# Differential attention and a convolution branch on eight cores: zigzag blocks, and the depthwise convolution by 16 phases

**Profiler page.** The page is one execution under the profiler, slowest core; times in us unless marked ns, Lnnn a source line. Parts: engine busy times, 40 slices in busy tenths (PEclk is TensorE's granted clock), DMA queues, the critical chain, the costliest instruction groups (busy, mean ns, idle before and its releaser), DMA issues.

```text
span 1696.2 us, 42670 instructions; the slowest of 8 cores (1685.8 to 1696.2 us)
## 1 busy us (share of the span) xinstructions
PE 1608.3 (95%) x15584; PEld 1021.3 (60%) x15584; DVE 925.1 (55%) x2435; ACT 768.7 (45%) x973; POOL 460.1 (27%) x965
## 2 busy tenths in 40 slices
PE   4899986998999999999999999999999999999997
PEld 2566664466777777777777777766544444444443
DVE  1768364454664756656556565566453572571625
ACT  1112122765666666666666666677430220220210
POOL 2124265633343434334334343321100000000000
PEclk9999998999999999999999999999999999999999
DMA  9764686032424424245234111192546446446441
GB/s 136 131 149 120 120 159 100 10 61 42 68 46 70 89 37 79 46 70 80 45 53 72 21 36 21 24 191 61 196 149 177 178 169 197 174 150 174 176 173 73
DMA packets 154219, 174.70 MB, mean 103 GB/s; under 512 B 120224, under 2 KB 131872, under 8 KB 145184
## 3 DMA queue, kind: packets, MB, share of 16 engines
q1 hardware_dynamic: 131520, 109.34, 24.2%
q0 software_dynamic: 22496, 62.63, 19.8%
HBM read 179.00 MB, written 34.60 MB: 126 GB/s over the span
## 4 chain that ended last, share of the span: by engine, by line
PE 86%; DMA 5%; DVE 3%; issue 3%; ACT 1%; POOL 1%; DVEq 0%; ACTq 0%; SPq 0%; POOLq 0%
PE P L840 15%; PE P L890 13%; PE P L978 13%; PE P L1009 11%; PE P L869 8%; PE P L849 7%; PE P L744 6%; PE P L811 3%; PE P L908 2%; PE P L759 2%; DMA ud<-ust 2%; PE P L998 2%; DMA xh<-xhT 2%; ACT PT L1125 1%; DMA KQ<-kq 1%
## 5 line engine op out<-in xcount | busy, mean ns | idle before, releaser
L1125 ACT ACTIVATE PT<-P 128x1024 bf16<-128x1024 f32 (+1 forms) x576 | 531.0, 974 | 244.3 <-PE P L869 243.0
L890 PE MATMUL P<-VX,PT 128*128 128x129 bf16 x4352 | 309.5, 221 | 11.2 <-DVE PT L1410 5.6
L890 PEld LDWEIGHTS P<-VX,PT 128*128 128x128 bf16 x4352 | 280.5, 98 | 47.8 <-issue 16.3
L840 PE MATMUL P<-wqkv,xo_bf 128*128 128x384 bf16 x1024 | 198.7, 330 | 4.5 <-DVE rb L1404 4.5
L869 PE MATMUL P<-KQ 64*128 64x128 bf16 x4352 | 182.6, 218 | 13.6 <-issue 6.9
L1400 DVE CAST VX<-P 128x128 bf16<-128x128 f32 x224 | 65.1, 291 | 225.7 <-PE P L840 223.4
L612 POOL TENSOR_TENSOR kq<-ra,rb 128x128 bf16<-128x128 f32 (+1 forms) x256 | 111.2, 435 | 255.8 <-DVE rb L1404 240.8
L840 PE MATMUL P<-wqkv,xn 128*128 128x256 bf16 x1024 | 146.2, 280 | 18.2 <-DVE rb L1404 11.4
L869 PEld LDWEIGHTS P<-KQ 64*128 64x128 bf16 x4352 | 128.0, 94 | 50.5 <-issue 18.0
L744 PE MATMUL P<-xo_bf,wgl 128*128 128x512 bf16 x512 | 115.9, 385 | 21.5 <-DMA xo_bf<-xoT 19.9
L840 PEld LDWEIGHTS P<-wqkv,xo_bf 128*128 128x128 bf16 x1024 | 92.2, 98 | 66.4 <-issue 7.6
(11 more groups left out here) (139 smaller groups left out, 2203.1 us busy)
## 6 DMA issues: line engine op xcount, KB each, us to landing
W<-wfb SPq DMA_DIRECT2D x26, 1024.0 KB, 5.6
Wb<-wfb SPq DMA_DIRECT2D x26, 1024.0 KB, 5.0
wfb<-w_ff POOLq DMA_DIRECT2D x16, 1024.0 KB, 8.7
Wc<-wfb SPq DMA_DIRECT2D x12, 1024.0 KB, 4.9
xo<-xown POOLq DMA_DIRECT2D x16, 512.0 KB, 4.2
y<-h POOLq DMA_DIRECT2D x16, 512.0 KB, 4.5
wqkv<-w_qkv POOLq DMA_DIRECT2D x8, 768.0 KB, 8.5
ud<-ust SPq DMA_DIRECT2D x16, 320.0 KB, 4.6
```

Of the source, the lines that this page charges most:

```text
L840: mm = pe.matmul(P8[:, u.bank, c0:384], block_tokens(k, kk, u.i), k.wqkv[u.h % 2][:, kk, c0:384], start=(kk == 0), stop=(kk == KC - 1))
L890: mm = pe.matmul(P8[:, 4 + b.jj % 2, c * 129:(c + 1) * 129], pt[:, c, i * 128:(i + 1) * 128], k.VX[b.h % 2][:, sl, 0:129], start=(b.first ...
L1125: ac.activation(out=k.PT[b.n % NP][:, :, 0:n], in_=P8[:, 2 * b.buf:2 * b.buf + 2, 0:n], func=AF.Exp, bias=0.0, scale=0.125).then_inc(s["s_ ...
```

**Timings so far.**

| | before |
|---|---|
| time, median of 3 runs | 1692.88 us (1689.97 to 1696.88) |
| span of the profiled execution, slowest of 8 cores | 1696.2 us (the cores: 1685.8 to 1696.2) |
| TensorE busy | 1608.3 us, 95% |
| VectorE busy | 925.1 us, 55% |
| ScalarE busy | 768.7 us, 45% |
| GpSimd busy | 460.1 us, 27% |
| DMA | 174.70 MB in 154,219 packets, 120,224 of them under 512 B |
| chain that ended last | PE 86%, DMA 5%, DVE 3%, issue 3% |

**Task.**

```python
proj = x @ w_in                                   # (4, 4096, 1024) -> q, k, v, glu, gates
q, k, v, glu, gates = split(proj)
att = chunk_causal_diff_attention(rope(q), rope(k), v, lam)      # 8 heads, two softmaxes each
att = rms_norm(att, subln_g) * (1 - lam_init)
ga, gb = split(glu + b_glu)
u = ga * sigmoid(gb)
u = causal_depthwise_conv(u, dw_kernel) + dw_bias                # 31 taps, 1024 channels
u = silu(layer_norm(u, conv_ln_g, conv_ln_b))
conv = u @ w_pw2 + b_pw2
g_att, g_conv = split(sigmoid(gates + b_gate))
mixed = (g_att * att + g_conv * conv) @ w_out
h = layer_norm(ALPHA * x + mixed, ln1_g, ln1_b)
out = layer_norm(ALPHA * h + square(relu(h @ w_ff1)) @ w_ff2, ln2_g, ln2_b)
```

**Modification.** Core `half` of a pair now owns block `2j + (half xor j's parity)`, so that the owned blocks come in neighbouring pairs, and only one of two needs its 32 halo tokens from the input (256 halo tokens instead of 512); the other's halo is copied from the core's own GLU result. The depthwise convolution has 8 channels by 16 phases on the partitions, 3 matmuls for each of 128 channel groups over all tokens (384 matmuls of 128 columns, where there were 640). GLU goes in 40 steps: token pieces 0 and 1 of the first four channel groups ahead of the rest. One LayerNorm over all tokens takes the place of two, the squares move from GpSimd to ScalarE, and the spread of mean and deviation takes 32 matmuls instead of 96. The loads at the start are cut and ordered otherwise. The attention's two last slots are swapped in odd blocks, with a third piece of mask.

```diff
+def make_steps():
+
+    steps = [(c, t) for t in range(2) for c in range(4)]
+    for c in range(4):
+        steps += [(c, HALO), (c, 2), (c, 3)]
+    for c in range(4, KC):
+        steps += [(c, HALO), (c, 0), (c, 1), (c, 2), (c, 3)]
+    return steps
+
+
+STEPS = make_steps()
+CONV_AT = {16: [0], 19: [1], 22: [2], 24: [3], 29: [4], 34: [5], 39: [6]}
+STAT_AT = {19: [0], 22: [1], 24: [2], 27: [3], 32: [4], 37: [5]}
+TAPS_AT = {8: [0], 9: [1], 10: [2], 11: [3], 12: [4], 13: [5], 14: [6], 15: [7], 17: [8, 9], 18: [10], 19: [11],
+           20: [12], 21: [13, 14], 22: [15], 23: [16, 17], 24: [18, 19], 25: [20], 26: [21], 27: [22], 28: [23],
+           30: [24], 31: [25], 32: [26], 33: [27], 35: [28], 36: [29], 37: [30], 38: [31]}
+SQUARE_AT = {18: [0], 21: [1], 24: [2], 26: [3], 31: [4], 36: [5]}
...
-    k.dwl_in = dt("dwl", [128, KC, 320], F32, kind="ExternalInput").ap()
-    k.hv_in = dt("hv", [128, 1], F32, kind="ExternalInput").ap()
-    k.ud = dt("ud", [2, D, 1280], BF16, kind="Internal").ap()
+    k.dwl_in = dt("dwl", [128, KC, 768], F32, kind="ExternalInput").ap()
+    k.hv_in = dt("hv", [128, 2], F32, kind="ExternalInput").ap()
+    k.ud = dt("ud", [D, 2560], BF16, kind="Internal").ap()
...
+    def spread(c):
+        sp.wait_ge(s["s_us"], c + 1)
+        rows = k.ud[c * 128:(c + 1) * 128, :]
+        sp.dma_start(out=rows, in_=k.ust[c % 4][:, :, :, :].rearrange("p q j n -> p (q j n)")
+                     ).then_inc(s["d_ud%d" % (c % 4)], 16)
+        sp.wait_ge(s["d_ud%d" % (c % 4)], 16 * (c // 4 + 1))
+        if c >= 3:
+            sp.wait_ge(s["s_conv"], 4 * (c - 2))
+        sp.dma_start(out=k.U2[c % 3][:, :, :], in_=rows.rearrange("(g c) (q f) -> (c q) g f", c=8, q=16)
+                     ).then_inc(s["d_u2%d" % (c % 3)], 16)
+
+
+    def gather(c):
+        sp.wait_ge(s["s_y"], 4 * (c + 1))
+        for hf in range(2):
+            half = k.zd[hf, c * 128:(c + 1) * 128, :]
+            sp.dma_start(out=half.rearrange("(g c) (q f) -> (c q) g f", c=8, q=16),
+                         in_=k.cq[c % 2][:, :, hf * 64:(hf + 1) * 64]).then_inc(s["d_zd"], 16)
+        sp.wait_ge(s["d_zd"], 32 * (c + 1))
+        sp.wait_ge(s["s_wm"], 4 * (c + 1))
+        sp.dma_start(out=k.cm[:, c, :].rearrange("p (h f) -> p h f", h=2),
+                     in_=k.zd[:, c * 128:(c + 1) * 128, :].rearrange("h p f -> p h f")).then_inc(s["d_cr"], 16)
+
+    for c in range(KC):
+        spread(c)
+        if c == 3:
+            gather(1)
+            gather(2)
+        elif c >= 2:
+            gather(c - 2 if c == 2 else c - 1)
     gather(7)
...
+    load_first(k, 0)
+    load_xt0(k, 0)
+    load_xt0(k, 1)
+    load_first(k, 1)
+    load_xt0(k, 2)
+    load_xt0(k, 3)
     load_wgl(k, 1)
-    load_xh(k, 0)
-    po.dma_start(out=k.cb[:, :], in_=k.cblk[:, :]).then_inc(s["d_cb"], 16)
-    po.dma_start(out=k.cm[:, :, 1024:1344], in_=k.dwl_in[:, :, :]).then_inc(s["d_cb"], 16)
     load_wgl(k, 2)
-    load_wgl(k, 3)
-    load_xt(k, 2)
-    load_xt(k, 3)
-    load_xh(k, 1)
     po.memset(k.cst[:, 3:4], -0.5)
     for i in range(31):
         po.memset(k.invf[:, i:i + 1], float(np.float32(10000.0) ** np.float32(-(2.0 * i) / 64.0)))
     po.memset(k.invf[:, 31:32], float(np.float32(10000.0) ** np.float32(-62.0 / 64.0))).then_inc(s["s_cst"], 1)
-
-
-    def squares(e):
-        cut = group_cut(k, e)
-        po.wait_ge(s["s_y"], e + 1)
-        if e >= 2:
-            po.wait_ge(s["s_stat"], e - 1)
-        po.tensor_tensor(out=k.ysq[e % 2][:, :, :], in0=cut, in1=cut, op=ALU.mult).then_inc(s["s_ysq"], 1)
+    load_wgl(k, 3)
+    load_xt(k, 1)
+    po.dma_start(out=k.xh[:, :, :], in_=k.xhT[:, :].rearrange("(k p) n -> p k n", p=128)).then_inc(s["d_xh"], 16)
+    load_xt(k, 2)
+    po.dma_start(out=k.cb[:, :], in_=k.cblk[:, :]).then_inc(s["d_cb"], 16)
+    load_dwl(k, 0, 2, "d_dwa")
+    load_xt(k, 3)
+    load_dwl(k, 2, 8, "d_dwb")
...
+    load_wgl(k, 4)
+    load_wqkv(k, 0)
+    load_wgl(k, 5)
+    load_wgl(k, 6)
+    po.wait_ge(s["s_trig"], 2)
+    po.dma_start(out=k.wpw[:, :, :], in_=k.w_pw2[:, :].rearrange("(k p) n -> p k n", p=128)).then_inc(s["d_wpw"], 16)
+    load_wgl(k, 7)
+    for tg in range(4):
+        load_xn(tg)
...
+        c, t = STEPS[g]
+        n = 256 if t == HALO else 512
+        if (c, t) == (0, 0):
+            pe.wait_ge(s["d_wglx"], 16)
+        else:
+            pe.wait_ge(s["d_wgl%d" % (c % NG)], 16 * (c // NG + 1))
+        if t == HALO:
+            pe.wait_ge(s["d_xh"], 16)
+        elif t:
+            pe.wait_ge(s["d_xt%d" % t], 16)
+        if g >= 2:
+            pe.wait_ge(s["s_u"], g - 1)
+
+        def product(part, kk):
+            rhs = k.xh[:, kk, :] if t == HALO else own_tokens(k, kk, t) if c < NG else phase_tokens(k, kk, t)
+            bank = P8[:, 2 * part + g % 2, 0:n]
+            if t != HALO and c >= NG:
+                bank = bank.rearrange("p (q j n) -> p q j n", q=4, n=8)
+            return pe.matmul(bank, k.wgl[c % NG][:, kk, part * 128:(part + 1) * 128], rhs,
+                             start=(kk == 0), stop=(kk == KC - 1))
+
+        if (c, t) == (0, 0):
+            for quarter in range(4):
+                pe.wait_ge(s["d_xt0%d" % quarter if quarter else "d_xt0"], 16)
+                if quarter == 2:
+                    pe.wait_ge(s["d_wgl0"], 16)
+                for part in range(2):
+                    for kk in range(2 * quarter, 2 * quarter + 2):
+                        mm = product(part, kk)
+        else:
             for part in range(2):
                 for kk in range(KC):
-                    rhs = k.xh[hf][:, kk, :] if t == 2 else phase_tokens(k, kk, hf, t) if u else own_tokens(k, kk, t)
-                    bank = P8[:, 2 * part + g % 2, 0:n]
-                    if t < 2 and u:
-                        bank = bank.rearrange("p (q j n) -> p q j n", q=4, n=16)
-                    mm = pe.matmul(bank, k.wgl[c % NG][:, kk, part * 128:(part + 1) * 128], rhs,
-                                   start=(kk == 0), stop=(kk == KC - 1))
-            mm.then_inc(s["s_glu"], 1)
-
-    def conv(u):
-        hf, c = step(u)
-        pe.wait_ge(s["s_wm"], 2 * c + 2)
-        pe.wait_ge(s["d_u2%d" % (u % 4)], 16 * (u // 4 + 1))
-        for b in range(2):
-            if u >= 1:
-                pe.wait_ge(s["s_y"], 2 * u - 1 + b)
+                    mm = product(part, kk)
+        mm.then_inc(s["s_glu"], 1)
...
+    def conv(c):
+        pe.wait_ge(s["d_u2%d" % (c % 3)], 16 * (c // 3 + 1))
+        for b in range(4):
+            e = 4 * c + b
+            pe.wait_ge(s["s_wm"], e + 1)
+            if e >= 3:
+                pe.wait_ge(s["s_y"], e - 2)
             for gi in range(4):
-                rows = k.U2[u % 4][:, 4 * b + gi, :].rearrange("p (j n) -> p j n", n=20)
-                out = P8[:, 4 + b, gi * 128:(gi + 1) * 128].rearrange("p (j n) -> p j n", n=16)
-                for m in range(5):
-                    mm = pe.matmul(out, k.Wm[c % 4][:, 4 * b + gi, m, :], rows[:, :, 4 - m:20 - m], start=(m == 0),
-                                   stop=(m == 4))
+                rows = k.U2[c % 3][:, 4 * b + gi, :].rearrange("p (j n) -> p j n", n=10)
+                out = P8[:, 4 + e % 3, gi * 128:(gi + 1) * 128].rearrange("p (j n) -> p j n", n=8)
+                for m in range(3):
+                    mm = pe.matmul(out, k.Wm[c % 2][:, 4 * b + gi, m, :], rows[:, :, 2 - m:10 - m], start=(m == 0),
+                                   stop=(m == 2))
             mm.then_inc(s["s_conv"], 1)
...
+    def spread(i):
+        pe.wait_ge(s["s_parts"], i + 1)
+        if i == 0:
+            pe.wait_ge(s["s_y"], 32)
+            pe.wait_ge(s["s_norm"], 1)
+        else:
             pe.wait_ge(s["s_bc"], 2)
-        else:
-            pe.wait_ge(s["s_rope"], NB)
-            pe.wait_ge(s["s_vx"], NB)
-        for q in range(8):
-            for part in range(3):
-                mm = pe.matmul(P8[:, 2 * hf * i + q // 4, q % 4 * 128:q % 4 * 128 + 128],
-                               k.first[:, q:q + 1].to_broadcast([128, 128]), k.parts[i][:, part, :],
-                               start=(q % 4 == 0 and part == 0), stop=False, skip_group_check=True)
+        for q in range(16):
+            mm = pe.matmul(P8[:, 4 + q // 4, q % 4 * 128:q % 4 * 128 + 128],
+                           k.sel[:, q:q + 1].to_broadcast([128, 128]), k.parts[i][:, :],
+                           start=(q % 4 == 0), stop=(q % 4 == 3), skip_group_check=True)
         mm.then_inc(s["s_spread"], 1)
...
+    for g in range(len(STEPS)):
+        glu(g)
+        for c in CONV_AT.get(g, []):
+            conv(c)
+        for c in STAT_AT.get(g, []):
+            stats(c)
+    pe.wait_ge(s["s_u"], len(STEPS))
+    for u in units[0:NB]:
+        if u.u >= 8 and u.i % 8 == 0:
             pe.wait_ge(s["d_xn%d" % (u.i // 8)], 16)
         whole(u)
-        if u.u == 26:
-            spread(1, 0)
+        if u.u == 3:
+            stats(6)
+        if u.u == 7:
+            conv(7)
+        if u.u == 11:
```

(296 more changed lines are left out.)

381 lines of the change are left out of this document (121 added, 260 removed).

**Outcome.** Run time stayed within half a per cent, up by 0.39%.

The changed kernel took 1702.38 us (median of 10 runs) beside 1693.97 us (median of 10) of the kernel before: a ratio of 1.0039, with a 95% interval of 1.0024 to 1.0054. It became slower by about 7 us, 0.4%, which at a margin of 2% counts as the same time; 42 us less had been forecast. On the two chips of the experiments some cores often ran at a lower granted clock than the rest, so the experiments are compared by the mean span of the cores of those dies (cores 0 to 3, 4 to 7) of which every core kept a clock of 0.975 or more.

What follows compares the result with a forecast made beforehand. Limits up to 292 us: arriving loads at the start, full TensorE from 80 to 240 us, then DMA engines at share 1.00 until 280 us. Sum: 1692.9 - 31 - 3 - 8 = 1651 us, range 1633 to 1673.

Steps and rivals of the forecast that it cites:

- Half the halo takes 15.9 us from TensorE: Before the point-wise product: half the halo products, 31.8/2 = 15.9 us, leave TensorE's path.
- fewer depthwise matmuls 15.0 us: In the depthwise convolution: 384 instead of 640 matmuls of the same 128 columns, at 58.5 ns each, save 15.0 us.
- Both stand where TensorE is full: From 80 to 240 us TensorE is full, so halo and depthwise savings together take 31 us off the time.
- 3 us of gain at the start: At the start, with 28.9 us of TensorE idle: a quarter of the first tokens suffices for the first matmul; 3 us gained.
- 8 us back from the stall at 240 us: Between 240 and 280 us, 20 us idle: earlier requests for tokens, pointwise weights and head weights recover about 8 us.
- VectorE's tap tables stay at 58 us: VectorE's tap tables, 8 + 8 becoming 32 of 0.6 times the size, take 58 us and may hold a few halo steps.
- The strongest way to slower: VectorE and doubled small DMA pieces add two 20 us idle stretches as at 240 us: 1702 us; chance of slower 0.04.
- Nothing expected behind 350 us: Behind 350 us attention keeps its count of blocks per core; nothing expected there from the zigzag but the smaller halo.

**Why the prediction was wrong.**

The forecast was 1651 us (1633 to 1673); measured were 1702.38 us. It took 31 us of TensorE work off the time, as if TensorE would stay full; this step failed.

**Main cause.** The removed TensorE work was real, but TensorE was no longer full where it was taken out. The depthwise input goes through DRAM, and its reload consists of 2,048 pieces of 320 bytes. Where bulk loads were under way, this reload took 25.5 and 18.7 us in place of the 5.2 us of the median, and TensorE, whose order is fixed, stood for 32.0 us before the depthwise matmuls. With the reload in whole rows of 5 KB, the bulk loads untouched, these waits fell to between 4.4 and 10.5 us on the eight cores; with the convolution's store in whole rows of 2 KB too, the mean span of the cores fell from 1694.3 to 1670.9 us. (Both runs move the same bytes to other places than the convolution needs; they show times, and are no kernels to use.) With the bulk loads moved to later times instead, every reload landed within 8.9 us and the mean span fell by 14.1 us. So most of the lateness needs both, many small pieces and a bulk load beside them; whole rows beside the loads still took up to 12.2 us. The Trainium skill says ("DMA: Bandwidth & Descriptors", section "Queues, rings and completion order") that each DMA engine goes round the queues that have work, one packet at a time. The runs agree with that, 25.5 us against at most 12.2 us for the same bytes beside the same loads, but they don't part it from another cost that grows with the count of pieces.

Why the kernel before didn't feel it: it had slow reloads too, up to 17.5 us for half the bytes in pieces of the same 320 bytes, but its convolution ran three steps of 11.9 us, some 36 us, behind the GLU result. The change lets TensorE reach the second convolution 17.7 us after the store of its input was issued (80.7 to 98.4 us), and the eighth 13.7 us after (216.2 to 229.9 us); store and reload took 32 and 29 us.

Point by point:

- *Half the halo takes 15.9 us from TensorE, fewer depthwise matmuls 15.0 us.* The halo was right, 31.8 to 15.6 us. The depthwise fell from 40.5 to 29.4 us, 11.1 us: 384 matmuls at 76.6 ns each instead of 63 ns, at a granted clock of 0.83 to 0.92 in the stages that hold the long waits. TensorE's busy time up to 320 us fell by 26.4 us.
- *Both stand where TensorE is full, so 31 us leave the time.* This is the step that failed. It took the fullness of 80 to 240 us as given, where it was a property of the old order with its long lag. Besides, 10.7 of the 31.8 us of halo products stood ahead of 80 us, where TensorE was not full. Idle time in the first 320 us rose by the same 26.4 us, from 51.5 to 77.9 us.
- *3 us of gain at the start.* About right: idle time in the first 80 us fell from 28.9 to 24.5 us.
- *8 us back from the stall at 240 us.* Wrong: from 200 to 320 us TensorE idles 28.5 us, where it idled 22.6 us. In the old stall TensorE waited 6.6 us for the loads of tokens themselves and 15.9 us for the rope; now these loads meet the last reload, for which it waits 15.3 us.
- *VectorE's tap tables stay at 58 us and may hold some steps.* Mis-sized: 30.1 us. VectorE does cost something elsewhere: the last quarter of a convolution takes the bank of its first and waits for the bias, VectorE's pass that empties the bank, 9.8 us in all. With the statistics' sums put ahead of that quarter the time fell by another 3.8 us.
- *The strongest way to slower, two more stalls of 20 us by VectorE and small DMA pieces, 1702 us.* That its time was met is luck, and its mechanism was half right: it took 31 us off and put 40 us on, where work fell and idle time rose by 26.4 us each. There were two stalls of about 15 us, by small pieces. But the pieces that had been suspected, the halved ones of the store, were not what stalled TensorE first; that was the reload, whose pieces had kept their 320 bytes. The time rose by 0.4%, which at a margin of 2% counts as the same; the chances given, 0.04 for same and 0.04 for slower, were far too small.
- *Nothing expected behind 350 us.* From the end of the pointwise product to the end of the attention the cores took 851.5 us in the mean, 848.6 us before: 2.9 us more, for a reason that stays open. The MLP part is unchanged, 494.5 to 495.3 us on every core. In the two profiled executions the pointwise product began 2.0 us earlier in the mean and the mean span still grew by 2.3 us, so what made the changed kernel slower, and not merely no faster, lies from that product on there. These 2.3 us are a third of the 7 us that the timed runs show; where the rest lies stays open.

Of the 51 us between forecast and result, 23 are shown for the small pieces (1694.3 to 1670.9 us) and about 4 for the bias; 5 us are work that was counted too large, 8 us the stall that didn't shrink, 3 us the attention. These terms overlap, and the rest was not taken apart.

**What to carry to other kernels.**

When work is taken from an engine that is full, ask what arrives for it meanwhile and how much earlier it will now be wanted: a transfer that was hidden by a lag of 36 us shows when the lag is 14 to 18 us. Cost a round trip through DRAM not by its median landing but by its landing beside the bulk loads that run then, and count its pieces: the same 640 KB took 25.5 us in pieces of 320 bytes and at most 12.2 us in whole rows. A kernel that is to use whole rows must still bring the values to their places, which no run here did. Moving a load out of the way of one transfer can put it in the way of the next one on the queue: with the bulk loads moved, TensorE waited 13.7 us for the rope.

**What was not expected of the hardware.**

- VectorE's tap tables: 128x2560 bf16 took 3,007 ns in the mean (2,818 ns in the median), 1.17 (1.10) ns an element; 128x1536 took 950 ns, 0.62 ns an element. Before, one operand repeated each element eight times along the innermost run; after, both run through neighbouring elements there. The Trainium skill ("VectorE: DVE Perf Modes", section "Mode 2×_1P — pack two bf16 into one 32-bit read") has two results a cycle for 16-bit operands in steps of one. The ratio of 1.8 to 1.9 an element would agree with that if the form before gave one result a cycle, which no run here shows by itself.
- Issuing is held up too: behind a reload in small pieces, the issue of the next store on SyncE's queue took 19.3 us (0.3 us behind a reload in whole rows), and that of two stores in pieces of 128 bytes 18.1 us, where the pair took 0.9 us in rows of 2 KB.
